# Conditioning sums moved and packed, and the visits' table shortened, in a one-layer decoder with 32 experts

**Profiler page.** The page is one execution under the profiler, slowest core; times in us unless marked ns, Lnnn a source line. Parts: engine busy times, 40 slices in busy tenths (PEclk is TensorE's granted clock), DMA queues, the critical chain, the costliest instruction groups (busy, mean ns, idle before and its releaser), DMA issues.

```text
span 2495.3 us, 44455 instructions
## 1 busy us (share of the span) xinstructions
PE 2341.1 (94%) x17128; PEld 1946.7 (78%) x17129; DVE 1088.5 (44%) x2771; ACT 442.0 (18%) x896; POOL 242.7 (10%) x333
## 2 busy tenths in 40 slices
PE   6999999998982999999999999999999999999994
PEld 2444575667862888878899999999999999999993
DVE  6599344663556434444344343333333333322322
ACT  2100011551110121121211212111111111101102
POOL 3000000001000101111011110101100000100002
PEclk9999999899985999999999999999999999999997
DMA  9211116001214999999999999898888777777634
GB/s 303 92 34 34 34 38 207 1 2 70 77 60 146 346 311 303 298 305 296 296 302 303 297 299 302 263 276 252 257 251 249 228 224 223 225 226 216 213 104 148
DMA packets 467474, 506.15 MB, mean 203 GB/s; under 512 B 19416, under 2 KB 452264, under 8 KB 467400
## 3 DMA queue, kind: packets, MB, share of 16 engines
q1 hardware_dynamic: 445792, 467.69, 58.7%
q0 software_dynamic: 19344, 35.84, 5.8%
q10 hardware_dynamic: 2264, 1.57, 0.2%
HBM read 492.43 MB, written 47.19 MB: 216 GB/s over the span
## 4 chain that ended last, share of the span: by engine, by line
PE 92%; DVE 4%; issue 2%; DMA 1%; POOL 0%; ACT 0%; ACTq 0%; DVEq 0%; POOLq 0%; SPq 0%
PE bank L1154 51%; PE wide L1438 17%; PE wide L1154 11%; PE bank L1438 4%; PE wide L1404 2%; PE wide L1264 2%; PE bank L1291 1%; PE bank L1306 1%; PE bank L1380 1%; DVE arena L1076 1%; PE bank L1232 1%; DVE arena L847 0%; PE bank L1322 0%; PE wide L1243 0%; DMA ring<-sum_rows 0%
## 5 line engine op out<-in xcount | busy, mean ns | idle before, releaser
L1154 PE MATMUL bank<-arena,ring 128*128 128x128 f32 (+6 forms) x8448 | 1186.5, 303 | 27.8 <-DVE arena L1076 26.3
L1154 PEld LDWEIGHTS bank<-arena,ring 128*128 128x128 f32 x8448 | 1114.1, 193 | 97.7 <-issue 63.1
L1438 PE MATMUL wide<-ring,arena 128*32 128x256 f32 (+1 forms) x3200 | 419.8, 380 | 0.0
L1438 PEld LDWEIGHTS wide<-ring,arena 128*32 128x32 f32 (+1 forms) x3200 | 331.6, 147 | 73.4 <-issue 3.0
L1112 DVE TENSOR_SCALAR arena<-bank,bias_e 128x256 f32<-128x256 f32 x256 | 123.7, 483 | 581.3 <-PE bank L1154 581.2
L695 ACT ACTIVATE arena<-arena 128x256 f32<-128x256 f32 x256 | 106.6, 417 | 1279.3 <-DVE arena L1112 1279.3
L1076 DVE SCALAR_TENSOR_TENSOR arena<-wide,here,arena 128x512 f32<-128x512 f32 (+3 forms) x91 | 58.7, 645 | 362.1 <-PE wide L1438 361.7
L511 POOL TENSOR_TENSOR settled<-minus_half 1x1 f32<-1x1 f32 x99 | 25.6, 258 | 1448.6 <-DVE arena L1076 900.2
L789 DVE SCALAR_TENSOR_TENSOR arena<-arena,conv_cols 128x1024 f32<-128x1024 f32 x120 | 154.2, 1285 | 4.3
L679 ACT ACTIVATE arena<-wide,mod,scale 128x256 f32<-128x256 f32 x264 | 126.8, 560 | 143.7 <-PE wide L1404 143.7
L1154 PE MATMUL wide<-ring,arena 128*128 128x256 f32 x512 | 120.8, 399 | 6.5 <-issue 5.1
(11 more groups left out here) (272 smaller groups left out, 1502.3 us busy)
## 6 DMA issues: line engine op xcount, KB each, us to landing
ring<-in_w_gu SPq DMA_DIRECT2D x256, 1024.0 KB, 7.7
ring<-in_w_down SPq DMA_DIRECT2D x128, 1024.0 KB, 7.5
ring<-in_w_ada SPq DMA_DIRECT2D x24, 1024.0 KB, 6.1
ring<-in_w_in SPq DMA_DIRECT2D x10, 1024.0 KB, 11.9
arena<-in_x SPq DMA_DIRECT2D x16, 512.0 KB, 4.6
ring<-in_w_out SPq DMA_DIRECT2D x4, 1024.0 KB, 6.8
xn_rows<-arena SPq DMA_DIRECT2D x8, 512.0 KB, 2.6
sum_rows<-arena SPq DMA_DIRECT2D x8, 512.0 KB, 2.6
```

The source lines that it names most:

```text
L1154: ins = M.matmul(ps, w, m, start=i == 0, stop=i == len(pairs) - 1)
L1438: ins = M.matmul(ps[bank_q][at:at + m, col:col + PIECE], actT[:, k, token:token + m], w[:, k, :], start=k == 0, stop=k == FT - 1)
```

**Old kernel.**

- time, median of 3 runs: 2498.22 us (2498.07 to 2500.88)
- the profiled execution: 2497.08 us, span 2495.3 us
- TensorE matmuls, busy: 2341.1 us, 94% of the span
- VectorE, busy: 1088.5 us, 44%
- ScalarE / GpSimd, busy: 442.0 us / 242.7 us
- mean granted TensorE clock of the span: 0.965 of full
- DMA from 1000 to 1500 us: 0.97 busy, 300 GB/s
- DMA from 1500 to 2000 us: 0.83 busy, 257 GB/s

**Reference program.**

```python
c_act = jax.nn.silu(c)
mod = (c_act @ w_ada[l] + b_ada[l])[:, None, :]
sh1, sc1, gt1, sh2, sc2, gt2 = jnp.split(mod, 6, axis=-1)
h = modulate(rms_norm(x, g_mix[l]), sh1, sc1)
a, g, q, k, v = jnp.split(h @ w_in[l], splits, axis=-1)
conv_out = conformer_conv(a, g, conv_w[l], conv_b[l], conv_ln_g[l], conv_ln_b[l])
q, k = apply_partial_rotary(q, cos, sin), apply_partial_rotary(k, cos, sin)
attn_out = dilated_mixture_attention(q, k, v)
x = x + gt1 * (jnp.concatenate([conv_out, attn_out], axis=-1) @ w_out[l])
h2 = modulate(rms_norm(x, g_ffn[l]), sh2, sc2)
x = x + gt2 * routed_ffn(h2, w_router[l], b_router[l], w_gu[l], b_gu[l], w_down[l], b_down[l])
return rms_norm(x, g_final)
```

**Modification.**

- The 16 later pieces of `w_ada` are loaded and multiplied during the convolution's inputs. `part_sums` runs each product with a stationary operand of 32 columns and puts consecutive contraction blocks on four different quarters of the partitions; ScalarE copies the sums, a product with a column of 1/32 (`turn_part`) adds the four quarters and turns the row into columns, and `spread_gate` spreads each gate over the partitions again.
- The convolution's norm is moved up among the rotary steps, and one broadcast load of the bias row leaves the first loads.
- The table's sort is four rounds of the eight largest values with their replacement in place of two comparisons of 32x32 keys. The last two tiles' sums and the further visits' part of the table come behind the first visit's list. The gates' split into three bf16 numbers is done tile by tile in the loop.
- The router's product is 128 columns wide, the 32 repeated four times, and a narrow visit signals half of its output rows early.

```diff
-            sp.wait_ge(S["small_loaded"], 16 * 13)
+            sp.wait_ge(S["small_loaded"], 16 * 12)
...
+                if n == ADA2:
+                    for i, ag_piece in enumerate(ag_pieces):
+                        sp.dma_start(ring[:, RING1 + i], ag_piece).then_inc(ag_loaded[i], 16)
...
+            store_sums(TT - 2)
+            store_sums(TT - 1)
+            sp.wait_ge(S["more_ready"], 1)
...
+            pool.wait_ge(S["ada2_copied"], 1)
+            link(G.tensor_tensor(ada2[:, :], ada2_sum[:, :], cols[:, C_ADA + 2 * KD:C_ADA + 6 * KD], ALU.add))
+            link(G.tensor_scalar(scale2[:, :], mod2[:, KD:2 * KD], 1.0, None, ALU.add))
+            G.tensor_tensor(scale2[:, :], scale2[:, :], cols[:, C_FFN:C_FFN + KD], ALU.mult).then_inc(S["scale2_made"], 1)
...
-            act.dma_start(gate1_b[:, :], b_ada[2 * D:3 * D].partition_broadcast(P)).then_inc(S["small_loaded"], 16)
...
+                act.wait_ge(S["part_summed"], 2 * i + 2)
+                if i >= 2:
+                    act.wait_ge(S["part_turned"], i - 1)
+                A.copy(part_sb[i % 2], half(i % 2)).then_inc(S["part_copied"], 1)
+            act.wait_ge(S["part_turned"], 8)
+            A.copy(ada2_sum[:, :], bank[2][:, 0:4 * KD]).then_inc(S["ada2_copied"], 1)
...
+                if t == 4:
+                    act.wait_ge(S["var_made"], 1)
+                    A.activation(norm_tmp[0], norm_tmp[1], ACT.Sqrt).then_inc(S["std_made"], 1)
+                if t == 6:
+                    sigmoid_z(0)
+                    sigmoid_z(1)
+            sigmoid_z(2)
+            sigmoid_z(3)
+            act.wait_ge(S["gates_spread"], 1)
+            act.wait_ge(S["q_rotated"], 4 * QT)
+            A.copy(gate1_b[:, :], wide[0][:, :]).then_inc(S["gate1_made"], 1)
 
...
+            centre()
...
+                if i == 5:
+                    dve.wait_ge(S["var_summed"], 2 * CT)
+                    V.tensor_scalar(norm_tmp[1], wide[1][:, :], 1.0 / CH, EPS, ALU.mult, ALU.add).then_inc(S["var_made"], 1)
                 if i == 9:
...
+                    V.reciprocal(norm_tmp[1], norm_tmp[0]).then_inc(S["inverted"], 1)
+                    dve.wait_ge(S["inverted"], 1)
+                if i == 11:
+                    turn_z(0)
+                    turn_z(1)
+                if i == 13:
+                    turn_z(2)
+                    turn_z(3)
+                    close_conv(0)
+                    close_conv(1)
+
+            dve.wait_ge(S["gates_spread"], 2)
+            dve.wait_ge(S["conv_out"], 1)
+            V.tensor_copy(gate2_b, wide[1][:, :]).then_inc(S["gate2_made"], 1)
 
             def masked(i):
...
+                link(V.tensor_copy(g_cols[:, t, :, 3], gates[:, t, :]))
+                link(V.tensor_tensor(g_rest[:, t, :], gates[:, t, :], g_cols[:, t, :, 3], ALU.subtract))
+                link(V.tensor_copy(g_cols[:, t, :, 4], g_rest[:, t, :]))
+                link(V.tensor_tensor(g_rest[:, t, :], g_rest[:, t, :], g_cols[:, t, :, 4], ALU.subtract))
+                V.tensor_copy(g_cols[:, t, :, 5], g_rest[:, t, :])
...
+                if t == TT - 1:
+                    normalise_rows(t)
...
-            link(V.tensor_copy(g_cols[:, :, :, 3], gates))
-            link(V.tensor_tensor(g_rest, gates, g_cols[:, :, :, 3], ALU.subtract))
-            link(V.tensor_copy(g_cols[:, :, :, 4], g_rest))
-            link(V.tensor_tensor(g_rest, g_rest, g_cols[:, :, :, 4], ALU.subtract))
-            link(V.tensor_copy(g_cols[:, :, :, 5], g_rest))
-
-            link(V.memset(wide[1][:, :], 0.0))
...
-            link(V.tensor_scalar(key[:, :], n_fit[:, :], -float(NE), float(NE * CLASSES), ALU.mult, ALU.add))
-            link(V.tensor_tensor(key[:, :], key[:, :], iota_f[:, :], ALU.add))
-            link(V.tensor_tensor(keys, key[:, :].unsqueeze(1).to_broadcast([P, NE, NE]), key[:, :].unsqueeze(2).to_broadcast([P, NE, NE]), ALU.is_lt))
-            link(V.reduce_sum(out=rank[:, :], in_=keys, axis=AX_X))
-            link(V.tensor_tensor(keys, rank[:, :].unsqueeze(1).to_broadcast([P, NE, NE]), iota_f[:, :].unsqueeze(2).to_broadcast([P, NE, NE]), ALU.is_equal))
-            link(V.tensor_tensor(keys, keys, key[:, :].unsqueeze(1).to_broadcast([P, NE, NE]), ALU.mult))
-            link(V.reduce_sum(out=rank[:, :], in_=keys, axis=AX_X))
-            link(V.tensor_copy(key_i[:, :], rank[:, :]))
+            link(V.scalar_tensor_tensor(out=key[:, :], in0=n_fit[:, :], scalar=float(NE), in1=iota_f[:, :], op0=ALU.mult, op1=ALU.subtract))
+            left = key
+            for i in range(4):
+                link(V.max(out=order[:, 8 * i:8 * i + 8], in_=left[:, :]))
+                if i < 3:
+                    link(V.match_replace(out=rest_key[:, :], in_to_replace=order[:, 8 * i:8 * i + 8], in_values=left[:, :], imm_value=-1e6))
+                    left = rest_key
+            link(V.tensor_scalar(order[:, :], order[:, :], -1.0, float(NE * CLASSES), ALU.mult, ALU.add))
+            link(V.tensor_copy(key_i[:, :], order[:, :]))
             V.tensor_scalar(v_int[:, 0, 0:NE], key_i[:, :], NE - 1, None, ALU.bitwise_and)
             V.tensor_scalar(v_int[:, 1, 0:NE], key_i[:, :], NE.bit_length() - 1, None, ALU.logical_shift_right)
...
+            def more_visits():
+                link(V.tensor_scalar(more_e[:, :], cnt[:, :], float(SLOTS), None, ALU.is_gt))
+                for q in (2.0 * SLOTS, 3.0 * SLOTS):
+                    link(V.scalar_tensor_tensor(out=more_e[:, :], in0=cnt[:, :], scalar=q, in1=more_e[:, :], op0=ALU.is_gt, op1=ALU.add))
+                link(V.tensor_tensor_scan(out=incl[:, :], data0=more_e[:, :], data1=hit[:, :], initial=0.0, op0=ALU.add, op1=ALU.add))
+                at_o = iota_f[:, 0:MORE].unsqueeze(2).to_broadcast([P, MORE, NE])
+                link(V.tensor_tensor(is_before, incl[:, :].unsqueeze(1).to_broadcast([P, MORE, NE]), at_o, ALU.is_le))
+                link(V.tensor_tensor(more_before, is_before, more_e[:, :].unsqueeze(1).to_broadcast([P, MORE, NE]), ALU.mult))
...
+                        if ins is not None and early:
+                            ins.then_inc(S["y_made"], 2)
+                            early = False
...
             write_list(0)
+            sum_up(TT - 2)
             read_list(0)
+            sum_up(TT - 1)
+            more_visits()
...
+            def part_sums(q):
+
+                if q >= 2:
+                    pe.wait_ge(S["part_copied"], q - 1)
+                for i in range(2):
+                    w = piece(ADA2 + 2 * q + i)
+                    for k in range(KD):
+                        quad = slice(32 * (k % 4), 32 * (k % 4) + 32)
+                        ins = M.matmul(bank[q % 2][quad, i * PIECE:(i + 1) * PIECE], c_bc[:, k, :], w[:, k, :], start=k < 4, stop=k >= 4)
+                    ins.then_inc(S["part_summed"], 1)
+
+            def turn_part(q):
+
+                pe.wait_ge(S["part_copied"], q + 1)
                 for i in range(4):
-                    w = piece(first + i)
-                    product(wide[0][:, i * PIECE:(i + 1) * PIECE], ((c_bc[:, k, :], w[:, k, :]) for k in range(KD))).then_inc(S["gates_summed"], 1)
+                    ins = M.matmul(bank[2][:, 4 * q + i:4 * q + i + 1], part_sb[q % 2][:, i * P:(i + 1) * P], share[:, :], start=True, stop=True)
+                ins.then_inc(S["part_turned"], 1)
+
+            def spread_gate(ps, first):
+
+                for k in range(KD):
+                    ins = M.matmul(ps[:, k * P:(k + 1) * P], ada2[:, first + k:first + k + 1].to_broadcast([P, P]), ident[:, :],
+                                   start=True, stop=True)
+                ins.then_inc(S["gates_spread"], 1)
...
+                if i == 0:
+                    pe.wait_ge(S["c_spread"], 1)
+                    pe.wait_ge(S["consts_made"], 1)
+                else:
+                    turn_part(i - 1)
+                part_sums(i)
...
+                if i == 13:
+
+                    pe.wait_ge(S["conv_made"], CT)
+                    pe.wait_ge(S["sig_made"], 2 * CT)
+                    for g in range(2):
+                        product(half(4 + g), ((ones[:, :], conv[:, ct, g * HALF:(g + 1) * HALF]) for ct in range(CT))).then_inc(S["mean_summed"], 1)
...
+            pe.wait_ge(S["scale2_made"], 1)
             pe.wait_ge(S["centred"], 2 * CT)
-            mod_rows(ADA2)
-            pe.wait_ge(S["q_rotated"], 4 * QT)
-            pe.wait_ge(S["qkv_copied"], 4 * QT + TT)
-            mod_sums(ADA2 + 4)
-            pe.wait_ge(S["gate_made"], 1)
-            mod_rows(ADA2 + 12)
-            turn_mod(8)
+            spread_gate(wide[0], 0)
+            pe.wait_ge(S["var_made"], 1)
+            spread_gate(wide[1], 3 * KD)
 
...
-                    product(bank[0][:, 0:NE], ((h2T[s % 2][:, k, :], wr[:, k, :]) for k in range(KD))).then_inc(S["logits_summed"], 1)
-            pe.wait_ge(S["picked_made"], TT + 1)
```

(120 more changed lines are left out.)

117 lines of the change are left out of this document (54 added, 63 removed).

**After the run.** Faster: a run takes 3.7% less time than it did.

The changed kernel takes 2405.9 us (median of 4 runs, 2403.8 to 2408.2) against 2499.5 us before on the same chip (4 runs, 2498.1 to 2500.9). The ratio is 0.9626, with a 95% interval of 0.9609 to 0.9642: 94 us less, where 50 were forecast.

A forecast was written before the change was run, and what follows sets the result against it. It took TensorE to bound the dense part and VectorE the stretch behind the router; 26 + 20 + 4 = 50 us off 2498.2 gave 2448 us, range 2434 to 2468, with 0.96 for faster by over 0.2%.

The forecast's parts named there:

- the dense part: Work before the attention, bound by TensorE: taking out the four later modulation rows, 55.5 us, gives about 26 us.
- the early signal of narrow visits gives little where the weights' DMA sets their pace: At the end of narrow visits: weights' DMA sets the pace, so signalling early gives 0 to 5 us in all.
- 2 us for the first loads: At the kernel's start: the shorter first loads give about 2 us.
- The packed sums: Modulation sums before the attention: the same 128 products in 32-column operands, 256 recorded matmuls, take 14 us.
- turning and spreading: Before the attention: turning partial sums (64 recorded matmuls) and spreading two gates (32) take about 10 us.
- the pause ahead of the attention: The attention waits about 5 us for the last rotation and the gates' copies.
- The convolution's taps stayed hidden: In the dense part: the convolution's taps on VectorE stay hidden behind Q and K.
- the router and the table: Behind the router, where VectorE is alone in the chain until the visits' table is ready: some 20 us gained.
- the sum that stands between writing and reading the first list: Behind the router: one sum left on the path, costing about 2 us.

**Why the prediction was wrong.**

**The main cause of the outcome.** The change saves 94 us in three large parts and one small one: 38 us by the early signal at the end of a narrow visit, 31 us in the dense part, where the four later modulation rows became 32-column products on four quarters of the array, 16 us behind the router, and 8 us by a router product of 128 columns, which keeps TensorE's clock up. The kernel before with the early signal as its only change took 2462.6 us against 2501.1. The changed kernel has 2407.6 us on that scale (0.9626 x 2501.1), and without the early signal it took 2444.2 us. The 16 us are read from the two traces alone.

**The step that failed: "the early signal of narrow visits gives little where the weights' DMA sets their pace", 0 to 5 us.** The sum had 2 us for it. It gave 38.5 us when it was put alone into the kernel before, and 36.6 us were lost when it was taken out of the changed kernel. The step read a DMA share of 0.97 at 300 GB/s as a bound. It was not one, and the same trace had moved 344 GB/s with a share of 1.08 from 800 to 900 us: the loads of a visit are issued as TensorE frees slots, so their rate follows TensorE's. With the signal the same loads run faster, here in 100 us of the changed kernel (start and end, length, busy PE, PEld, DVE, ACT, POOL, granted clock, DMA share, GB/s):

```profile
1000.00:1100.00 100.00, 100.00 (x1127) 89.59 (x1120) 49.34 (x155) 18.39 (x38) 14.68 (x18) 1.00 1.03 327
```

With the signal alone in the kernel before, the share in these 100 us is 1.03 too, at 327 GB/s. The same 100 us of the kernel before show what should have been read:

```profile
1000.00:1100.00 100.00, 95.78 (x1056) 85.75 (x1055) 44.51 (x141) 18.40 (x38) 14.46 (x17) 0.98 0.97 300
```

TensorE stands still for 4.2 us of the 100, and the row of waits puts that down to VectorE's last output rows (17 times, 9 of 2.1 us and 8 of 0.92 us, 26.3 us in the span), not to a load. A visit's first two products only need half of VectorE's signals of the visit before; narrow visits gave all four at the end. Behind seven of the pauses of 2.1 us the next group of 128 matmuls took 16.2 us and not 14.56, 11.4 us more that the pause brought with it: in the two kernels with the signal no first group behind a boundary of such visits is slow. The term was thus missed twice: for the wait, and for the clock behind it. Of the 44 us between forecast and measurement, 36 are this term.

**A term that was left out: the clock in the loop of the output projection.** That the router's product became 128 columns wide, in place of 32, was put at nothing without a reason. It takes 2.02 us in place of 1.94, and the loop becomes 8.5 us shorter (152.4 to 143.9 us), because in five of eight tiles the 64 matmuls behind it take 14.0 us in place of 15.7. With the narrow product put back alone the kernel took 2416.1 us against 2407.6. The uncertainty of that 2407.6 is 4 us; the length of the loop is read from the traces themselves. The granted clock was 0.76 in the first 7 us of such a tile's product with the narrow one; with the wide one the whole loop has 0.99. This is another 8 us of the 44.

The Trainium skill, "TensorE: Matmul & The Clock Gate", in its section "HAM oscillation — how this bites in real kernels", describes waits for a DMA between short groups of matmuls, after which the next group starts at the lower clock. The pauses at the visits' boundaries, 2.1 us of waiting for VectorE, agree in seven cases of nine (16.2 us behind them) and not in the other two. In the loop of the output projection the clock fell with no wait of TensorE just ahead, only a product of 32 columns, and there the measurement decides. The Trainium skill, "TensorE: Matmul & The Clock Gate", in its section "Why this matters for your kernels", names padding the dimension M as one remedy where matmuls thin in M let the clock oscillate; here it was the moving side of a product, 32 columns, that was padded, and that gained 8.5 us.

**What was right: the dense part, forecast at 26 us and 2 us for the first loads, measured 31.3 us.** The packed sums cost 14.9 us (14 forecast), turning and spreading about 11 us (8 turns of the sums into columns at 0.9 us, 3.7 us of spreading the gates; 10 forecast), the pause ahead of the attention 3.3 us (5 forecast); the first product came 2.6 us earlier (2 forecast). What was removed was 58.6 us and not 55.5, since the 16 small products that turned the old row, and the wait behind them, went with it. The convolution's taps stayed hidden, as forecast: VectorE waited 36.0 us for TensorE behind them. What moving the convolution's norm up gave is not shown, as no kernel without it was run. That the sums stand in the chain and run side by side is shown by undoing the packing alone, with all products on one quarter: 2451.0 us against the same 2407.6. The Trainium skill, "TensorEngine Tiling (Array Packing)", in its section "Theoretical Speedup", gives a speedup of up to 4x for a small dimension of at most 32; here it was 7.03 to 1.86 us, 3.8x.

**Right in mechanism, off in size: the router and the table, forecast at 20 us, measured 16.3 us.** The table was ready 21.5 us earlier, counted from the last output projection. Then 5.2 us were given back, which the prediction had as about 2 us: the sum that stands between writing and reading the first list also holds up the last bias product, which is ahead of the list's product in TensorE's order, and that took 3.75 us after a wait of 9.6 us. This is read from the trace; no kernel with the order turned round was run. That this stretch gave 4 us less than forecast and the dense part 3 us more, so that the two nearly cancel, is chance.

**What to carry to other kernels.**

A high DMA share in a steady loop need not be a bound where the loop itself paces the loads: look first at the row of waits of the engine that does the work, and multiply a small wait by its count and by what the clock does behind it. The end of one unit of work and the beginning of the next deserve a signal for each half of a buffer. Where TensorE's clock dips at the same place of every turn, try making the thin product next to it wider before anything else is moved.

**What the runs showed of the hardware.**

- Sixteen float32 matmuls with 32 moving columns took 1.94 us and with 128 columns 2.02 us, so the width was nearly free; but the clock fell within or right behind 15 of the 18 narrow ones of three traces (0.76 in the 7 us behind one of them), with no wait of TensorE that explains it, and at none of 18 wide ones. Which of the narrow ones it spares differs from trace to trace.
- A pause of 2.1 us was followed by a lower clock in seven of nine cases in the kernel before and in six of nine in the changed kernel without the early signal; behind the pauses of 0.92 us the group of 128 matmuls took 14.56 us each time that it was of the same shape (seven times in the kernel before). What tells them apart stays open.
- The DMA queues moved 327 GB/s in the narrow visits where 300 GB/s with a share of 0.97 had looked like their limit, and 344 GB/s from 800 to 900 us in the kernel before. The share itself reads 1.08 in those 100 us (and 1.11 in a window of 7 us), so 0.97 is no mark of a full queue.
